# Attention values computed transposed in column halves, with the output norm's weights moved onto w_out's rows

## The chip, the cores and the metric

The kernel runs on all 8 cores of one Trainium2 chip. Each core computes the block for 128 of the 1024 tokens (two requests of 512 tokens, four cores each) with no exchange between cores: keys and values of the whole request are computed again on each of its four cores. The metric is the device time of the slowest core in microseconds (us); lower is better. Before the change the median of three runs was 196.0 us (194.82, 196.0 and 217.12).

## The reference, cut to what matters

```python
h = rms_norm(x, norm_attn_g); proj = h @ w_in          # 1024 -> 768 + 1536 columns
# group A: 8 query heads over 2 key/value heads, RMS-normed q/k, axial rotary, all 512 keys
ya = global_gqa_attention(qa, ka, va)                  # softmax(q k^T / 8) v
# group B: 8 heads, window of 8 rows x 16 columns, learned relative bias
yb = neighbourhood_attention(qb, kb, vb, nat_rel_bias, rows)
y = concat([rms_norm(ya, out_norm_a_g), rms_norm(yb, out_norm_b_g)])
x = x + y @ w_out                                      # 1024 x 1024
u = square(relu(rms_norm(x, norm_mlp_g) @ w_up))       # 1024 -> 4096
x = x + u @ w_down                                     # 4096 -> 1024
out = rms_norm(x, final_norm_g)
```

All inputs are fp32. The two output norms each divide by the root mean square over 512 columns, so they need one number per token, and multiply each column by a gain.

## The kernel before, in words

**Precision.** The large products run in fp32r, which keeps fewer bits than fp32. Each operand is split into a high part (a cast to fp32r) and a low part (the rest, also fp32r), and each product is three matmuls: high by high, high by low, low by high (`three`, lines 536 to 538). The transposes, the products of the probabilities with the values (lines 649 and 662) and the sums over partitions (line 595) run in plain fp32. The trace shows each plain fp32 product as two load-and-matmul pairs (so the four products of `values_b` are 8 instructions), and each transpose as one.

**Weights.** 88 pieces of 512 KB or so, each 128 rows by 1024 columns, come from HBM in a fixed order over SyncE's queue (`load_piece`, line 491) into 13 ring slots, 8 slots that lie over attention's buffers and 6 slots that lie over x. ScalarE casts a piece to its high part (`split`, line 855, 8 slots `w_hi`), VectorE subtracts to get the low part (line 1064). For the last three pieces of w_out (`LO_ON_POOL`) GpSimd does it (line 1375). TensorE counts used pieces in `w_used`, on which loads and casts wait.

**Order.** Each engine's instructions stand in an order written out by hand, and semaphores tie them together. After the projections (0 to 50 us) come the last value projection pieces woven with group B's scores (50 to 64), the rest of attention (64 to 84), the output product (84 to 96), and the MLP (96 to 188), the last being 64 pieces of w_up and w_down.

**Attention.** There are 8 pairs of heads, 0 to 3 in group B and 4 to 7 in group A. For each, TensorE computes scores (`scores`, two heads at once on the two 64-row halves of the array), VectorE takes row maxima (`row_max`; lines 1183 and 1190), ScalarE exponentials with their row sums (`exponent`; lines 929 and 933). TensorE transposes the probabilities in 12 blocks (`turn_probs`, line 637; two PSUM banks in turn), and ScalarE (even blocks) and VectorE (odd blocks) copy them out (`keep_turned`, lines 945 and 1203). Then come the value products: `values_b` (line 649) and `values_a` (line 662). The stationary operand is a 128x128 block of transposed probabilities, the moving one a 128x64 block of values; the result has the 128 tokens on the partitions and 64 columns per head.

**From attention to w_out.** VectorE multiplies the result by the inverse row sums as it leaves PSUM (`head_out`, line 1219, into `y`). ScalarE squares and sums `y` for the norm (`square_y`, `root_y`). TensorE turns `y` (`turn_y`, line 736), ScalarE and VectorE write the high and low parts of the turned `y` times the gain (`yT_high`, line 962, `yT_low`, line 1226). TensorE multiplies by w_out: group B's four pieces (`out_b`), then group A's in two column halves. The norms' factors are per token and are applied when the products are added to x (lines 1267 and 1282), and the sum is turned for the MLP (`turn_x1`, line 769; `x1T_high`, line 1002; line 1289).

Of the kernel before, what the change touches and what calls it, by code (L numbers as in the profile page):

```python
# [70 lines left out]
LO_ON_POOL = [OUT + 5, OUT + 6, OUT + 7]  # L71
# [48 lines left out]
YT_BANKS = ((6, 6), (6, 7))  # L120
# [25 lines left out]


def lo_count(n):

    return sum((m in LO_ON_POOL) == (n in LO_ON_POOL) for m in range(n + 1))  # L150

# [15 lines left out]
def shape_constants(q):  # L167
# [14 lines left out]
    return rope  # L182

# [25 lines left out]
def encoder_program(nc, xkv_in, x_in, w_in, bias_c, final_gain, w_out, w_up, w_down, tables_c,  # L209
                    ident_c, y_out):  # L210
    with ExitStack() as ctx:
# [88 lines left out]
        y_ms = sb("y_ms", [P, 2])  # L300
# [24 lines left out]
        lo_dve = sem("lo_dve")  # L325
        lo_pool = sem("lo_pool")
# [31 lines left out]
        y_turned = sem("y_turned")  # L358
# [68 lines left out]
        def turned_block(banks, j):  # L427

            k = j % 2 if banks[0] != banks[1] else j
            return ps[banks[j // 2]][:, k * P:(k + 1) * P]  # L430

# [3 lines left out]

        def last_of_bank(banks, j):

            return 3 if banks[j // 2] == banks[1] else 1
# [34 lines left out]
        pj_q, pj_kv = pj[:, 0:AH * HD], pj[:, AH * HD:]  # L473

# [5 lines left out]
        def _(sp):  # L480
# [52 lines left out]
        def _(pe):  # L533
# [6 lines left out]
            def wait_piece(n):  # L540
                pe.wait_ge(lo_pool if n in LO_ON_POOL else lo_dve, lo_count(n))

# [98 lines left out]
            def values_b(p):  # L641

                wait_turned_sb(pe, p)
                if p == 0:
                    pe.wait_ge(vb_ready, 2)
                for half in range(2):
                    h = 2 * p + half
                    for t in range(2):
                        mm = nc.tensor.matmul(ps[Y_BANKS[GRP_B]][:, h * HD:(h + 1) * HD],
                                              turned[:, p % T_SLOTS, tok(2 * half + t)],  # L650
                                              vb[:, t, h * HD:(h + 1) * HD], start=(t == 0), stop=(t == 1))
                mm.then_inc(values_done, 1)

            def values_a(j):

                for half in range(2):
                    b = BH // 2 + 2 * j + half
                    wait_turned_sb(pe, b)
                    h = half * (AH // KVH) + j
                    for t in range(TILES):  # L660
                        v0 = t * KV + (KVH + half) * HD
                        mm = nc.tensor.matmul(ps[Y_BANKS[GRP_A]][:, h * HD:(h + 1) * HD],  # L662
                                              turned[:, b % T_SLOTS, tok(t)], pj_kv[:, v0:v0 + HD], start=(t == 0),
                                              stop=(t == TILES - 1))
                    mm.then_inc(values_done, 1)
# [60 lines left out]
            pe.wait_ge(probs_ready, BH + 4)  # L726
            scores(7)
# [3 lines left out]

            def turn_y(g):
                pe.wait_ge(y_written, g + 1)
                for j in range(4):
                    k = yT_block(g, j)
                    mm = nc.tensor.transpose(turned_block(YT_BANKS[g], j), y[:, k * P:(k + 1) * P], ident[:, :])
                mm.then_inc(y_turned, 1)
# [6 lines left out]
            def out_b(j):  # L744
                wait_piece(OUT + j)
                pe.wait_ge(yT_lo_ready, j + 1)
# [26 lines left out]
            for h in range(HALVES):  # L773
                for j in range(4):
                    wait_piece(OUT + 4 + j)
                    pe.wait_ge(yT_lo_ready, 4 + j + 1)
# [71 lines left out]
        def _(act):  # L848
            def split(n):
# [5 lines left out]
                nc.scalar.copy(hi(n), raw(n)).then_inc(hi_split, 1)  # L855
# [90 lines left out]

            def square_y(g):
                act.wait_ge(y_written, g + 1)
                nc.scalar.activation(square[:, g, :], y[:, half_cols(1 - g)], ACT.Square,
                                     accum_out=y_ms[:, g:g + 1]).then_inc(y_ms_ready, 1)  # L950

            def root_y(g):

                act.wait_ge(y_ms_ready, g + 1)
                nc.scalar.activation(y_rms[:, g:g + 1], y_ms[:, g:g + 1], ACT.Sqrt, bias=eps[:, 0:1],
                                     scale=1.0 / BANK).then_inc(y_rms_ready, 1)

            def yT_high(g):
                act.wait_ge(y_turned, g + 1)
                for j in range(4):  # L960
                    k = yT_block(g, j)
                    nc.scalar.mul(yT_hi[:, k, :], turned_block(YT_BANKS[g], j),
                                  gains[:, 0, k:k + 1]).then_inc(yT_hi_ready, 1)

            exponents(0)
# [5 lines left out]
            split(OUT)  # L971
# [9 lines left out]
            exponent(12)  # L981
            keep_turned(6)
            exponent(13)
            split(OUT + 4)
            square_y(GRP_B)
            exponent(14)
            keep_turned(8)
            exponent(15)
            act.wait_ge(tables_landed, 16)
            yT_high(GRP_B)  # L990
            keep_turned(10)
            root_y(GRP_B)
            splits(OUT + 5, OUT + 8)
# [439 lines left out]
```

## Time and profile before

| What | Value |
|---|---|
| Three runs, median | 196.0 us |
| The profiled execution's own time | 196.24 us |
| Its span, slowest core | 194.5 us (eight cores: 193.1 to 194.5) |
| Granted TensorE clock, mean of each core | 0.990 to 0.999 |
| TensorE matmul busy | 181.9 us, 94% |
| VectorE busy | 152.8 us, 79% |
| ScalarE busy | 146.6 us, 75% |
| GpSimd busy | 12.3 us, 6% |
| HBM read | 51.85 MB, 269 GB/s over the span |

The profiled execution took 1.7 us more than its span; that is what lies around the first and last instruction. The table gives averages over stages with different limits, so the stage that a change touches has to be read by itself, from the timeline of each engine.

### The profile page before, as it was taken

How to read it: one execution, taken by the hardware profiler on the slowest of the kernel's cores; microseconds unless marked ns; L12 is line 12 of the kernel's file. 1: busy time of each engine (PE TensorE's matmuls, PEld its weight loads, DVE VectorE, ACT ScalarE, POOL GpSimd, SP SyncE). 2: the span in 40 equal slices, each digit the busy share in tenths (PEclk: the TensorE clock that was granted, in tenths of full speed). 3: DMA queues.
4: the chain of work that ended last, by engine and by line, in shares of the span. 5: the costliest groups of instructions: out<-in, count | busy, mean ns of one | idle time of the engine just before them, and what ended most of it. 6: DMA issues, size and time to landing. Idle time of an engine off the chain costs nothing.

```text
span 194.5 us, 2737 instructions; the slowest of 8 cores (193.1 to 194.5 us)
## 1 busy us (share of the span) xinstructions
PE 181.9 (94%) x980; PEld 150.7 (78%) x980; DVE 152.8 (79%) x208; ACT 146.6 (75%) x231; POOL 12.3 (6%) x13
## 2 busy tenths in 40 slices
PE   7679689999999999999999999999999999999980
PEld 7679358778868788988687888888888888888880
DVE  0469694699793989718999999999969999599521
ACT  3778564987829896989369999998789777996112
POOL 0000001400000000067000000000000000000130
PEclk9999999999999999999999999999999999999997
DMA  5999999999999999307999999999999999991003
GB/s 134 265 314 251 324 333 282 339 284 312 332 342 301 297 305 410 143 0 175 309 270 336 340 292 334 321 349 329 295 322 322 372 319 320 325 350 53 0 3 108
DMA packets 16158, 52.56 MB, mean 270 GB/s; under 512 B 1680, under 2 KB 2064, under 8 KB 16144
## 3 DMA queue, kind: packets, MB, share of 16 engines
q1 hardware_dynamic: 16144, 52.38, 84.7%
q8 instruction: 8, 0.13, 0.3%
q14 instruction: 6, 0.05, 0.1%
HBM read 51.85 MB, written 0.52 MB: 269 GB/s over the span
## 4 chain that ended last, share of the span: by engine, by line
PE 69%; DVE 9%; DMA 8%; ACT 7%; issue 3%; SPq 2%; ACTq 0%; DVEq 0%
PE ps L536 18%; PE ps L538 17%; PE ps L537 17%; DMA w_raw<-w_in 8%; DVE w_lo L1064 5%; PE ps L576 5%; PE ps L662 3%; PE ps L580 3%; ACT w_hi L855 2%; SPq L491 2%; PE ps L792 2%; PE ps L637 2%; DVE x_sq L1074 1%; ACT probs L933 1%; PE ps L605 1%
## 5 line engine op out<-in xcount | busy, mean ns | idle before, releaser
L1064 DVE TENSOR_TENSOR w_lo<-w_raw,w_hi 128x1024 fp32r<-128x1024 f32 (+1 forms) x63 | 70.1, 1145 | 7.5 <-ACT w_hi L855 6.8
L855 ACT CAST w_hi<-w_raw 128x1024 fp32r<-128x1024 f32 (+1 forms) x66 | 62.2, 980 | 9.3 <-DMA w_raw<-w_in 5.6
L1064 DVE TENSOR_TENSOR late_lo<-late_raw,w_hi 128x1024 fp32r<-128x1024 f32 x24 | 28.0, 1222 | 4.3 <-ACT w_hi L855 4.2
L536 PE MATMUL ps<-w_hi,uT_hi 128*128 128x512 f32 (+1 forms) x72 | 26.7, 371 | 0.0
L538 PE MATMUL ps<-w_hi,uT_lo 128*128 128x512 f32 (+1 forms) x72 | 26.4, 367 | 0.0
L855 ACT CAST w_hi<-late_raw 128x1024 fp32r<-128x1024 f32 x24 | 24.2, 1056 | 2.4 <-PE ps L538 2.4
L536 PE MATMUL ps<-w_hi,x1T_hi 128*128 128x512 f32 x64 | 25.4, 397 | 0.0
L538 PE MATMUL ps<-w_hi,x1T_lo 128*128 128x512 f32 x64 | 25.0, 390 | 0.0
L537 PE MATMUL ps<-w_lo,x1T_hi 128*128 128x512 f32 x42 | 16.4, 390 | 0.0
L537 PE MATMUL ps<-late_lo,uT_hi 128*128 128x512 f32 (+1 forms) x44 | 15.9, 362 | 0.0
L538 PEld LDWEIGHTS ps<-w_hi,uT_lo 128*128 128x128 f32 x72 | 13.5, 188 | 2.4
L536 PEld LDWEIGHTS ps<-w_hi,uT_hi 128*128 128x128 f32 x72 | 13.5, 188 | 2.3
L536 PEld LDWEIGHTS ps<-w_hi,x1T_hi 128*128 128x128 f32 x64 | 12.0, 188 | 2.9 <-DVE w_lo L1064 0.3
L538 PEld LDWEIGHTS ps<-w_hi,x1T_lo 128*128 128x128 f32 x64 | 12.0, 188 | 2.6
L1078 DVE SCALAR_TENSOR_TENSOR x_lo<-w_raw,x_hi 128x512 fp32r<-128x512 f32 x8 | 6.0, 751 | 9.4 <-ACT x_hi L869 9.4
L580 PE MATMUL ps<-w_lo,x_hi 128*128 128x512 f32 x32 | 10.4, 406 | 1.4 <-DVE w_lo L1064 1.2
L576 PE MATMUL ps<-w_hi,x_hi 128*128 128x512 f32 x32 | 10.2, 401 | 1.2 <-ACT w_hi L855 1.1
L537 PE MATMUL ps<-w_lo,uT_hi 128*128 128x512 f32 (+1 forms) x28 | 10.5, 374 | 0.0
L1375 POOL TENSOR_TENSOR w_lo<-w_raw,w_hi 128x1024 fp32r<-128x1024 f32 x3 | 7.1, 2406 | 47.9 <-ACT w_hi L855 47.9
L576 PE MATMUL ps<-w_hi,x_lo 128*128 128x512 f32 x32 | 9.9, 392 | 0.0
L869 ACT ACTIVATE x_hi<-w_raw 128x512 fp32r<-128x512 f32 x8 | 5.7, 718 | 5.1 <-DMA w_raw<-xkv 5.1
L580 PEld LDWEIGHTS ps<-w_lo,x_hi 128*128 128x128 f32 x32 | 5.9, 188 | 4.4 <-DVE w_lo L1064 3.3
(147 smaller groups left out, 334.0 us busy)
## 6 DMA issues: line engine op xcount, KB each, us to landing
w_raw<-w_up SPq DMA_DIRECT2D x21, 512.0 KB, 16.2
late_raw<-w_down SPq DMA_DIRECT2D x19, 512.0 KB, 14.7
w_raw<-w_in SPq DMA_DIRECT2D x16, 512.0 KB, 16.9
w_raw<-w_down SPq DMA_DIRECT2D x13, 512.0 KB, 17.5
w_raw<-w_out SPq DMA_DIRECT2D x8, 512.0 KB, 17.8
w_raw<-xkv SPq DMA_DIRECT2D x8, 384.5 KB, 9.6
early_raw<-w_up SPq DMA_DIRECT2D x6, 512.0 KB, 12.8
late_raw<-w_up SPq DMA_DIRECT2D x5, 512.0 KB, 10.7
```

Source lines behind the costliest of these rows:

```text
L491: sp.dma_start(dst, src).then_inc(landed(n)[0], 16)
L536: nc.tensor.matmul(out, a_hi, b_hi, start=first, stop=False, skip_group_check=shared)
L537: nc.tensor.matmul(out, a_hi, b_lo, start=False, stop=False, skip_group_check=shared)
L538: return nc.tensor.matmul(out, a_lo, b_hi, start=False, stop=last, skip_group_check=shared)
L576: nc.tensor.matmul(ps[bank][:, :], x[:, k, tok(t)], hi(n)[:, c0:c0 + BANK], start=first and x is x_hi, stop=False)
L580: mm = nc.tensor.matmul(ps[bank][:, :], x_hi[:, k, tok(t)], lo(n)[:, c0:c0 + BANK], start=False, stop=last)
L662: mm = nc.tensor.matmul(ps[Y_BANKS[GRP_A]][:, h * HD:(h + 1) * HD], turned[:, b % T_SLOTS, tok(t)], pj_kv[:, v0:v0 + HD], start=(t == 0), ...
L855: nc.scalar.copy(hi(n), raw(n)).then_inc(hi_split, 1)
L869: nc.scalar.mul(x_hi[:, k, :], x_raw(k), x_gain(k)).then_inc(x_hi_ready, 1)
L1064: nc.vector.tensor_tensor(lo(n), raw(n), hi(n).bitcast(F32), ALU.subtract).then_inc(lo_dve, 1)
L1078: nc.vector.scalar_tensor_tensor(x_lo[:, k, :], x_raw(k), x_gain(k), x_hi[:, k, :].bitcast(F32), ALU.mult, ALU.subtract).then_inc(x_lo_rea ...
L1375: nc.gpsimd.tensor_tensor(lo(n), raw(n), hi(n).bitcast(F32), ALU.subtract).then_inc(lo_pool, 1)
```

## The change

Six edits, all between the scores and the output product:

- The value products swap their operands: the values (128x64) are stationary and the turned probabilities (128x128) are moving, so the result comes out transposed, 64 head dimensions by 128 tokens. The two heads of a pair go to the two halves of the partitions (`head_rows(half)`), that is, to the two column halves of the array, in alternation. To pair the heads so, w_out's rows and the gains are put in another order on the host (`paired_heads`).
- `turn_y` goes. As the tokens now lie along the free axis, the inverse row sums have to be there too: VectorE widens them (`widen_inverses`), TensorE transposes them (`scale_rows`, 4 transposes for each group), ScalarE copies them to SBUF (`keep_scale`), VectorE multiplies (`scale_y`).
- The square sums for the norms now run over partitions: ScalarE squares, TensorE sums with 4 products by a column of ones for each group (`mean_square`).
- The gains go onto w_out's rows as they are split: ScalarE's cast becomes a multiply by a per-partition factor, VectorE's subtraction one that multiplies first. High and low parts of the turned `y` become one ScalarE copy and one VectorE subtraction for each group, from SBUF.
- GpSimd computes no low parts any more; VectorE does w_out's last three too.
- Two casts of w_out and their low parts stand ahead of the exponentials of pair 0 and the low parts of q; the other six are spread. x's rows are loaded after w_out instead of before. `scores(6)` and `scores(7)` stand earlier on TensorE.

```diff
-LO_ON_POOL = [OUT + 5, OUT + 6, OUT + 7]
-YT_BANKS = ((6, 6), (6, 7))
+SCALE_BANKS, Y_STAT_BANKS = (7, 6), T_BANKS
...
-            sp.dma_start(x1[:, :], x_in).then_inc(tok_landed, 16)
             for n in range(OUT, UP[0]):
                 load_piece(n)
+            sp.dma_start(x1[:, :], x_in).then_inc(tok_landed, 16)
...
             def values_b(p):
...
+                for t in range(2):
+                    for half in range(2):
+                        h = 2 * p + half
+                        mm = nc.tensor.matmul(ps[Y_BANKS[GRP_B]][head_rows(half), tok(p)], vb[:, t, h * HD:(h + 1) * HD],
+                                              turned[:, p % T_SLOTS, tok(2 * half + t)], start=(t == 0), stop=(t == 1))
+                mm.then_inc(values_done, 1)
+
+            def values_a(j):
+
+                if j == 0:
+                    pe.wait_ge(scale_kept, GRP_B + 1)
                 for half in range(2):
...
+                    wait_turned_sb(pe, BH // 2 + 2 * j + half)
+                for t in range(TILES):
+                    for half in range(2):
+                        b = BH // 2 + 2 * j + half
                         v0 = t * KV + (KVH + half) * HD
+                        mm = nc.tensor.matmul(ps[Y_BANKS[GRP_A]][head_rows(half), tok(j)], pj_kv[:, v0:v0 + HD],
+                                              turned[:, b % T_SLOTS, tok(t)], start=(t == 0), stop=(t == TILES - 1))
...
+            def scale_rows(g):
+
+                pe.wait_ge(linv_wide_ready, g + 1)
+                if g == GRP_A:
+                    pe.wait_ge(y_written, GRP_B + 1)
+                for i in range(4):
+                    mm = nc.tensor.transpose(ps[SCALE_BANKS[g]][:, tok(i)], square[:, g, tok(i)], ident[:, :])
+                mm.then_inc(scales_done, 1)
+
+            def mean_square(g):
+
+                pe.wait_ge(y_sq_ready, g + 1)
+                for i in range(4):
+                    mm = nc.tensor.matmul(ps[Y_STAT_BANKS[g]][:, 0:1], square[:, g, tok(i)], ones[:, 0:1],
+                                          start=(i == 0), stop=(i == 3))
+                mm.then_inc(y_ms_ready, 1)
...
             turn_probs(4)
+            pe.wait_ge(probs_ready, BH + 2)
+            scores(6)
             turn_probs(5)
             values_b(2)
+            scale_rows(GRP_B)
             values_b(3)
-            pe.wait_ge(probs_ready, BH + 2)
-            scores(6)
+            pe.wait_ge(probs_ready, BH + 4)
+            scores(7)
...
-            turn_y(GRP_B)
             turn_probs(10)
             turn_probs(11)
             values_a(2)
+            scale_rows(GRP_A)
             values_a(3)
             out_b(0)
             out_b(1)
-            turn_y(GRP_A)
+            mean_square(GRP_B)
             out_b(2)
             out_b(3)
+            mean_square(GRP_A)
...
-                nc.scalar.copy(hi(n), raw(n)).then_inc(hi_split, 1)
+                if OUT <= n < UP[0]:
+                    ins = nc.scalar.mul(hi(n), raw(n), out_row_gain(n))
...
+            act.wait_ge(tables_landed, 16)
+            splits(OUT, OUT + 2)
             exponents(0)
             exponents(1)
             keep_turned(0)
...
+                if OUT <= n < UP[0]:
+                    ins = nc.vector.scalar_tensor_tensor(lo(n), raw(n), out_row_gain(n), hi(n).bitcast(F32), ALU.mult,
+                                                         ALU.subtract)
...
             row_maxes(3)
             row_maxes(4)
-            split(OUT)
-            row_max(10)
+            invert_sums(GRP_B)
             keep_turned(3)
-            row_max(11)
-            split(OUT + 1)
+            widen_inverses(GRP_B)
+            row_maxes(5)
+            split(OUT + 2)
             keep_turned(5)
-            splits(OUT + 2, OUT + 4)
             row_maxes(6)
+            split(OUT + 3)
+            row_maxes(7)
             keep_turned(7)
-            head_out(GRP_B)
-            row_maxes(7)
+            scale_y(GRP_B)
+            split(OUT + 4)
             keep_turned(9)
...
+            invert_sums(GRP_A)
+            widen_inverses(GRP_A)
             keep_turned(11)
             yT_low(GRP_B)
-            head_out(GRP_A)
+            split(OUT + 5)
+            scale_y(GRP_A)
             yT_low(GRP_A)
+            splits(OUT + 6, OUT + 8)
             split(UP[0])
```

## Rows read from the trace of the kernel before

**Rows 1.** Busy time by stretch: engine busy (instructions), granted clock, DMA share, GB/s.
```profile
core 0: us, PE busy (x) PEld busy (x) DVE busy (x) ACT busy (x) POOL busy (x), PEclk, DMA share, GB/s
...
66.00:76.00 10.00, 9.86 (x81) 8.28 (x80) 9.40 (x13) 7.92 (x18) 0.00 (x0) 1.00 0.99 333
76.00:85.00 9.00, 8.94 (x72) 8.26 (x73) 6.14 (x12) 8.97 (x20) 0.89 (x1) 1.00 0.41 160
85.00:95.00 10.00, 9.69 (x46) 7.75 (x45) 6.36 (x12) 6.77 (x12) 6.25 (x3) 1.00 0.64 154
95.00:115.00 20.00, 20.00 (x96) 16.20 (x95) 19.50 (x28) 17.87 (x29) 0.00 (x0) 1.00 0.99 318
```

**Rows 2.** Timeline of TensorE's matmuls: start, duration, count, shape, idle before.
```profile
64.50 0.40 PE L623 MATMUL ps<-kT_hi,qT_lo 64*128 64x512 f32 x2
64.83 0.66 PE L637 MATMUL ps<-ident,probs 128*128 128x128 f32 x4
65.32 1.00 PE L649 MATMUL ps<-vb,turned 128*128 128x64 f32 x8
66.25 0.50 PE L619 MATMUL ps<-kT_hi,qT_hi 64*128 64x512 f32 x2
66.59 0.39 PE L621 MATMUL ps<-kT_lo,qT_hi 64*128 64x512 f32 x2
66.82 0.40 PE L623 MATMUL ps<-kT_hi,qT_lo 64*128 64x512 f32 x2
...
76.06 1.25 PE L637 MATMUL ps<-ident,probs 128*128 128x128 f32 x8 [0.21 <-ACT turned L945]
...
80.53 3.68 PE L662 MATMUL ps<-pj,turned 128*128 128x64 f32 x32
84.02 0.48 PE L536 MATMUL ps<-w_hi,yT_hi 128*128 128x512 f32 x1
...
86.86 0.60 PE L736 MATMUL ps<-ident,y 128*128 128x128 f32 x4
87.21 0.48 PE L536 MATMUL ps<-w_hi,yT_hi 128*128 128x512 f32 x1
...
94.59 0.44 PE L769 MATMUL ps<-ident,x 128*128 128x128 f32 x2 [0.31 <-DVE x L1282]
```

**Rows 3.** One line's instructions (warm-up, L549): duration ns min/median/max.
```profile
L549 PEld LDWEIGHTS ps<-ones x16: 287/333/333, 1.0 to 4.2; 128*128 128x128 f32 x16
```

**Rows 4.** Timeline of TensorE at the warm-up.
```profile
1.03 3.78 PE L549 MATMUL ps<-ones 128*128 128x128 f32 x16 [1.03 <-POOL ones L1362]
```

**Rows 5.** Groups of instructions, 50 to 100 us: count, busy us, mean ns, idle before.
```profile
L662 PEld LDWEIGHTS ps<-pj,turned 128*128 128x128 f32 x64 | 7.4, 192 | 0.0
```

**Rows 6.** The chain of waits at x's sums: start, us, what.
```profile
31.64 0.80 PE ps L595 x8
```

**Rows 7.** Timeline of VectorE.
```profile
62.04 0.69 DVE L1164 SCALAR_TENSOR_TENSOR qT_lo<-ps,qT_hi 128x512 fp32r<-128x512 f32 x1 [2.27 <-ACT qT_hi L909]
...
65.19 1.28 DVE L1183 TENSOR_REDUCE negmax<-ps 128x1 f32<-128x512 f32 x2
...
69.32 1.22 DVE L1064 TENSOR_TENSOR w_lo<-w_raw,w_hi 128x1024 fp32r<-128x1024 f32 x1
...
80.78 0.69 DVE L1203 COPY turned<-ps 128x512 f32<-128x512 f32 x1 [1.12 <-PE ps L637]
...
89.60 2.73 DVE L1064 TENSOR_TENSOR w_lo<-w_raw,w_hi 128x1024 fp32r<-128x1024 f32 x1 [0.33 <-ACT w_hi L855]
```

**Rows 8.** Timeline of ScalarE.
```profile
57.32 0.51 ACT L929 ACTIVATE probs<-sB,negmax 128x256 f32<-128x256 f32 x1 [4.28 <-DVE negmax L1190]
...
80.85 0.64 ACT L945 COPY turned<-ps 128x512 f32<-128x512 f32 x1
81.51 1.28 ACT L955 ACT_TABLE_LOAD   x1
```

**Rows 9.** Timeline of GpSimd between 50 and 100 us.
```profile
84.11 7.14 POOL L1375 TENSOR_TENSOR w_lo<-w_raw,w_hi 128x1024 fp32r<-128x1024 f32 x3 [47.90 <-ACT w_hi L855]
```

**Rows 10.** DMA issues between 38.3 and 38.5 us: count, KB each, us to landing.
```profile
x<-x_rows SPq DMA_DIRECT2D x1, 512.0 KB, 15.1
w_raw<-w_out SPq DMA_DIRECT2D x1, 512.0 KB, 15.8
```

**Rows 11.** Timeline of SyncE's queue.
```profile
37.60 0.73 SPq L516 DMA_DIRECT2D x<-x_rows  x1
38.37 9.47 SPq L491 DMA_DIRECT2D w_raw<-w_out  x8
...
85.68 0.33 SPq L491 DMA_DIRECT2D w_raw<-w_up  x1
```

More of the change, by code:

```diff
@@ L182, in shape_constants, with paired_heads @@
     return rope
+def paired_heads(rows):
+    half = rows[:AH * HD].reshape(KVH, AH // KVH, HD, *rows.shape[1:]).swapaxes(0, 1)
+    return np.concatenate([half.reshape(AH * HD, *rows.shape[1:]), rows[AH * HD:]])
 def tables_layout(rope, qk_gains, row_gains):
@@ L473, in encoder_program, with out_row_gain @@
         pj_q, pj_kv = pj[:, 0:AH * HD], pj[:, AH * HD:]
+        def out_row_gain(n):
+            k = yT_block((n - OUT) // 4, (n - OUT) % 4)
+            return gains[:, 0, k:k + 1]
         def wait_turned_sb(eng, block):
@@ L645, in values_b @@
                     pe.wait_ge(vb_ready, 2)
[L646 to L651, printed above, removed]
+                for t in range(2):
[3 more added lines that the diff above has]
+                                              turned[:, p % T_SLOTS, tok(2 * half + t)], start=(t == 0), stop=(t == 1))
@@ L730, in _ @@
             values_a(1)
[L732 to L737, printed above, removed]
             def out_product(g, j, h):
@@ L1221, in yT_low, with widen_inverses @@
-            def yT_low(g):
-                for j in range(4):
-                    k = yT_block(g, j)
-                    dve.wait_ge(yT_hi_ready, 4 * g + last_of_bank(YT_BANKS[g], j) + 1)
-                    nc.vector.scalar_tensor_tensor(yT_lo[:, k, :], turned_block(YT_BANKS[g], j),
-                                                   gains[:, 0, k:k + 1], yT_hi[:, k, :].bitcast(F32), ALU.mult,
-                                                   ALU.subtract).then_inc(yT_lo_ready, 1)
+            def widen_inverses(g):
+                dve.wait_ge(linv_ready, g + 1)
+                nc.vector.tensor_copy(square[:, g, :].rearrange("p (h d) -> p h d", d=HD),
+                                      over(linv[:, g * BH:(g + 1) * BH], 2, HD)).then_inc(linv_wide_ready, 1)
@@ new lines, in scale_y @@
+            def scale_y(g):
+                dve.wait_ge(values_done, (BH // 2, BLOCKS)[g])
+                dve.wait_ge(scale_kept, g + 1)
+                nc.vector.tensor_tensor(y[:, half_cols(1 - g)], ps[Y_BANKS[g]][:, :], square[:, 2 + g, :],
+                                        ALU.mult).then_inc(y_written, 1)
+            def yT_low(g):
+                cols = slice(4 * (1 - g), 4 * (2 - g))
+                dve.wait_ge(yT_hi_ready, g + 1)
+                nc.vector.tensor_tensor(flat(yT_lo[:, cols, :]), y[:, half_cols(1 - g)],
+                                        flat(yT_hi[:, cols, :]).bitcast(F32), ALU.subtract).then_inc(yT_lo_ready, 1)
@@ L1369, in _ @@
                 tabs_ready, 1)
-            def split(n):
-                if n not in LO_ON_POOL:
-                    return
-                pool.wait_ge(hi_split, n + 1)
-                nc.gpsimd.tensor_tensor(lo(n), raw(n), hi(n).bitcast(F32), ALU.subtract).then_inc(lo_pool, 1)
-            for n in range(OUT, UP[0]):
-                split(n)
             pool.wait_ge(out_gain_landed, 16)
@@ L1405 @@
     w = {n: np.asarray(inputs[n])[0] for n in ("w_in", "w_out", "w_up", "w_down")}
+    w["w_out"] = paired_heads(w["w_out"])
     bias = np.asarray(inputs["nat_rel_bias"])[0]
```

105 lines of the change are left out of this document (42 added, 63 removed).

## The prediction, made before the changed kernel ran

> **What bounds the kernel now.** I read the busy time by stretch first. TensorE is busy for 9.86 of 10 us, 8.94 of 9, 9.69 of 10 and 20.00 of 20 in the four stretches from 66 to 115 us, at a granted clock of 1.00, that is at 2.4 GHz [rows 1]. So attention's second half, the output product and the MLP are all paced by TensorE, and a microsecond it saves before 96 us moves everything behind it, if the others keep up. ScalarE is as full between 76 and 85 us (8.97 of 9), VectorE between 66 and 76 (9.40 of 10) [rows 1]: the change must be walked on them too. DMA is at 0.41 between 76 and 85 us, because the ring is full until w_out's first piece is used; the next load goes out at 85.68 us [rows 1, 11]. It is released by that same product, so an earlier output product starts DMA earlier by as much, and the MLP keeps its distance to its loads.
>
> **TensorE, term by term.** *Value products.* 32 instructions take from 80.53 to 84.02 us, 0.109 us each [rows 2]; `values_b` and `values_a` have 96 in all, 10.5 us. Each loads 128 columns and streams 64. What sets 0.109? `mean_square`'s like, x's sums, load 128 columns and stream one in 0.10 each (8 in 0.80 us) [rows 6]. So streaming one or 64 columns costs about the same and the load sets the pace. And 128 streamed columns? In the warm-up 16 instructions that load 128 and stream 128 take 3.78 us, 0.236 each, with loads recorded at 333 ns where those of the values take 192 [rows 3 to 5]; scaled by that, 0.136, an upper end for load and stream together. After the change an instruction loads 64 columns and streams 128, and neighbours go to different halves of the array. The nearest row for two halves at work together is the scores': two 512-column matmuls on row halves start 0.23 us apart as a pair (66.59 to 66.82) [rows 2], as long as one would take. If column halves pair as well, an instruction costs half of 0.11, 0.055; if not, 0.109 as now, at worst the 0.136. I take 0.055, as the row-half row is the nearest: 96 x (0.109 - 0.055) = -5.2 us. Ends: +2.6 and -5.2.
>
> *Changes of array shape.* The last score matmul (64.50) is followed by the transpose after 0.33 us, where one follows another after 0.23 (66.59 to 66.82) [rows 2]: a change between row halves and the full array costs 0.10. I count 7 such changes from pair 4's scores to the output product before, and 21 after, since every `values` block now stands between full-array transposes. 14 x 0.10 = +1.4 us; ends 0 and, if two drains are paid for each, +2.8.
>
> *Transposes.* `turn_y(B)` goes (4 transposes, 0.46 with its surroundings), `scale_rows` for B and A come (8 at 0.115, 0.9): +0.4. Two short waits on copies and exponentials, 0.21 us and some like it before later transposes [rows 2], some 0.6 in all, should go with the new order. Sum up to the first output product: -5.2 + 1.4 + 0.4 - 0.6 = -4.0, from 84.02 to 80.0 us.
>
> *Sums for the norm.* `mean_square` is 8 instructions for each group, and both stand between output products, on the path: 16 x 0.10 = +1.6. `turn_y(A)` goes, 0.35 (86.86 to 87.21), and the wait of 0.31 ahead of the first turn of x1 [rows 2]. Behind the output product's start: +0.95.
>
> **VectorE.** From 64.5 us to the end of `keep_turned(11)` its new order holds five pairs of row maxima (0.69 for the 256-wide one, 1.2 each for four 512-wide ones), five copies of turned blocks (0.6), three low parts (1.15), two inversions (0.19), two widenings (0.6, by a copy of 512 columns) and one scaling (0.6) [rows 7]: 0.7 + 4.8 + 3.0 + 3.5 + 0.4 + 1.2 + 0.6 = 14.2 us, so it ends at 78.7 if it never waits. It waits for the exponentials of pair 3, and once or twice for a turned block, by my walk 0.9 us together: 79.6. Before, that copy ended at 81.4 [rows 7]. Then TensorE still owes `scale_rows(A)` and `values_a(3)`, 0.5 + 1.0: the first output product starts at 81.1, not 80.0. This is the term that I let decide: -2.9 instead of -4.0. `yT_low(B)` is done by 80.2.
>
> The two low parts put ahead of q's (2.3 us) fall into a VectorE gap of 2.27 us [rows 7], so nothing; the form that multiplies first may make them 0.1 longer each, and then q's low part is 0.2 late. The other three that GpSimd gives back stand behind `scale_y(A)` and are ready near 86 us, product A near 89. GpSimd's three took 7.14 us, and VectorE's low part beside them 2.73 instead of 1.22 [rows 7, 9]; it ends one instruction before x1's sums, which is where the 0.31 us wait came from, and goes.
>
> **ScalarE.** The two casts ahead of the first exponential fall into a gap of 4.28 us that ends at 57.32 [rows 8]. Are the pieces there? x's rows, issued at 37.60, landed 15.1 us later, at 52.7; the first piece of w_out 15.8 us after 38.37, at 54.2 [rows 10, 11]. With x moved behind, w_out's pieces each take the place before: 52.7 and 54.2. The casts end near 55.3, with 2 us to spare; without that move they would end at 56.5, still covered. x's rows, now last, are needed near 88 us. In the rest ScalarE loses two casts and the small yT writes, gains two `keep_scale`, and walks `keep_turned(10)` to 78.5 instead of 81.3: it doesn't decide. Each multiplying cast may cost 0.1 more; 8 x 0.1 lies in slack. New is that `root_y(B)`, with a table load of 1.28 us [rows 8], waits for `mean_square(B)` at some 85 us and stands ahead of w_up's first cast, which is done at 87.5 for a product at 94: covered, and before it stood at 89.5.
>
> **Sum.** -2.9 + 0.95 = -1.95 us, against the profiled execution's 196.24 us: 194.3. That execution is 0.24 us above the median of the runs, 196.0, so 194.1 there. The MLP is untouched.
>
> **A rule against it.** In these rows loads and matmuls overlap: 32 pairs take 3.49 us, 0.109 each, while a load alone is recorded with 0.19 [rows 2, 5]. The Trainium skill (TensorE: Matmul & The Clock Gate, The mechanism) says that a weight load overlaps matmuls in flight only if its row group differs; here both halves use all 128 rows. This trace's overlap speaks against a strict reading. The mechanism is rival 4. On shape changes the skill (TensorEngine Tiling (Array Packing), Key Properties) says that a change of tiling mode drains TensorE; the 0.10 us rows agree.
>
> **Rivals.**
> 1. *Switches and VectorE cost nothing* (faster). If the halves pair and a change to column halves is free, and VectorE doesn't hold the last block, the sum is -5.2 + 0.4 - 0.6 + 0.95 = -4.45: 191.6. For it: VectorE's plain work ends at 78.7. Against: 0.10 us at each row-half change.
> 2. *The column halves don't pair.* Value products stay at 10.5 us, and the rest is 1.4 + 0.4 - 0.6 + 0.95 = +2.15: 198.2, and 200.8 at 0.136. For it: the two instructions of one fp32 product follow each other on the same half, and no row shows column halves at work.
> 3. *ScalarE and VectorE pass the wait round.* Transposes alternate between two banks, and each must be copied out; every value block now ends sooner and TensorE waits for copies and exponentials. If VectorE waits 2 us more, the gain is gone: 196.0. For it: both are 90 to 100% full in their stretch.
> 4. *Loads are not hidden* (slower). If a load of 64 columns (half of 0.109) stands in line with 0.109 of streaming, an instruction is 0.16: 96 x 0.055 = +5.2 on top of rival 2, 203.4. It decides from 0.127 us an instruction on, where 96 x 0.018 = 1.7 and rival 2's 2.15 make the 3.9 us that are 2%. Against: the overlap above.
>
> **Chances.** Forecast 0.48 (193.0 to 195.3), rival 1 0.18, rival 2 0.16, rival 3 0.11, rival 4 0.07. A measurement of this kernel tells about 2% from no change. Under 192.1: rival 1 and 0.02 of the forecast, 0.20. Over 199.9: rival 4 and 0.03 of rival 2's upper end, 0.10. The rest, 0.70, is within 2%. The range leaves out rival 4, rival 2's upper part and what lies below rival 1's sum by more than 0.3: 191.3 to 198.5.
>
> **What would show it.** Value instructions 0.055 us apart in `values_a` (a block of 16 in 0.9 instead of 1.75), or 0.107; 0.10 us ahead of and behind each block; the first output product at 81.1; an idle row of TensorE before `values_a(3)` released by VectorE's copy; 0.8 us for each `mean_square`; w_up's first product at 94.5 instead of 96.5; no VectorE low part over 1.3 us near 89; no ScalarE wait for w_out's landing before 57. The forecast is wrong if TensorE's idle time between 66 and 82 exceeds 2 us, or if the MLP, whose TensorE was full, takes another length.

## The result, and the profile after

The changed kernel took 193.72 us (median of 6 runs, 193.43 to 194.16), the kernel before 195.19 us (6 runs). The ratio is 0.9923 with a 95% interval of 0.9905 to 0.9940: faster by 0.8%, 1.5 us. That is clear of noise and within the 2% band. Forecast were 194.1 us and -1.95 us. Ratios go by fast runs: a few runs, 217.12 us of the kernel before and 215.24 us of a later set of the changed kernel among them, are some 10% longer, and the latter shows a granted clock of 0.81 to 0.93 on one die.

The timeline of TensorE's matmuls in the changed kernel (start, duration, count, shape, idle before), where the rows answer to [rows 2]. This view and those below are of each run's slowest core, unless another is named:

```profile
63.28 0.40 PE L616 MATMUL ps<-kT_hi,qT_hi 64*128 64x512 f32 x2
...
64.08 0.66 PE L634 MATMUL ps<-ident,probs 128*128 128x128 f32 x4
64.66 0.66 PE L646 MATMUL ps<-turned,vb 128*64 128x128 f32 x8
65.25 0.50 PE L616 MATMUL ps<-kT_hi,qT_hi 64*128 64x512 f32 x2
...
68.79 0.66 PE L634 MATMUL ps<-ident,probs 128*128 128x128 f32 x4
...
71.14 0.49 PE L616 MATMUL ps<-kT_hi,qT_hi 64*128 64x512 f32 x2
...
72.04 1.09 PE L634 MATMUL ps<-ident,probs 128*128 128x128 f32 x8
73.06 1.09 PE L660 MATMUL ps<-turned,pj 128*64 128x128 f32 x16
74.08 0.65 PE L634 MATMUL ps<-ident,probs 128*128 128x128 f32 x4
75.18 0.63 PE L634 MATMUL ps<-ident,probs 128*128 128x128 f32 x4 [0.44 <-DVE turned L1224]
...
76.77 0.65 PE L634 MATMUL ps<-ident,probs 128*128 128x128 f32 x4
77.57 0.63 PE L634 MATMUL ps<-ident,probs 128*128 128x128 f32 x4 [0.15 <-DVE turned L1224]
...
80.77 0.50 PE L533 MATMUL ps<-w_hi,yT_hi 128*128 128x512 f32 x1
...
83.62 0.95 PE L678 MATMUL ps<-ones,square 128*128 128x1 f32 x8
84.43 0.49 PE L533 MATMUL ps<-w_hi,yT_hi 128*128 128x512 f32 x1
...
94.17 0.39 PE L533 MATMUL ps<-w_hi,x1T_hi 128*128 128x512 f32 x1
```

A value block of 16 instructions now takes 1.02 us (73.06 to 74.08), where 32 took 3.49 [rows 2]. The two idle notes at line 634 are the new waits: the transposes of blocks 9 and 11 wait for VectorE's copies of blocks 7 and 9, which free their PSUM bank. An idle note counts from the modelled end of the matmul before, so starts tell more: the eight transposes around each wait take 1.66 us (74.08 to 75.74) and 1.36 us (76.77 to 78.13) up to the next block, where eight undisturbed ones take 1.02 (72.04 to 73.06). The two waits cost 1.0 us together. The norm's sums (line 678) take 0.81 us of the path, and the first output product starts at 80.77.

The three landmarks that I compare from here on are the first score matmul of pair 4 (63.28 here), the first output product (80.77) and the MLP's first product (94.17). Each stage's length, from start to start, is read so on all eight cores of each profile; the table gives the median, and the cores of one kernel differ by 0.05 us at most.

| Kernel | pair 4's scores to output product | to the MLP's first product | sum against before |
|---|---|---|---|
| before | 19.98 | 12.46 | |
| changed | 17.49 | 13.41 | -1.54 |
| value products half by half | 18.62 | 13.42 | -0.40 |
| fewer changes of shape | 17.25 | 13.40 | -1.79 |
| one product of four in the sums | 17.49 | 12.00 | -2.95 |
| small parts alone | 19.17 | 11.97 | -1.30 |
| no GpSimd alone | 19.99 | 12.82 | +0.37 |
| casts sooner, GpSimd kept | 19.97 | 11.97 | -0.50 |
| fewer changes, one low part later | 16.84 | 13.40 | -2.20 |
| the same, squares folded | 16.84 | 12.31 | -3.29 |
| the same, two low parts later | 16.83 | 12.31 | -3.30 |

The MLP, from the start of its first product to that of TensorE's last matmul, is 92.1 us in every one of them. So the time that a stage gains is what the kernel gains, as long as TensorE sets the pace there: the stage sum of -1.54 us stands beside -1.5 us in the runs. The profiled spans differ by more, 194.5 and 192.1 us. 0.75 us of that lies ahead of pair 4's scores, where the cores of one kernel already differ by over 1 us (the first transposes of the scores' operands start between 48.6 and 49.9 us in the kernel before, between 47.7 and 49.1 in the changed one).

The busy time by stretch, which answers to [rows 1], shows where the bound is now:

```profile
core 3: us, PE busy (x) PEld busy (x) DVE busy (x) ACT busy (x) POOL busy (x), PEclk, DMA share, GB/s
66.00:76.00 10.00, 9.56 (x90) 6.70 (x90) 9.16 (x14) 9.70 (x23) 0.00 (x0) 1.00 0.97 297
76.00:85.00 9.00, 8.85 (x83) 7.19 (x80) 7.85 (x11) 7.24 (x12) 0.00 (x0) 1.00 0.48 159
```

Between 66 and 76 us ScalarE is now the fullest (9.70 of 10; before it was 7.92), and TensorE has gone from 9.86 to 9.56. The windows don't hold quite the same work: pair 4's scores started at 64.03 there and start at 63.28 here. The granted clock is 1.00 as before, 2.4 GHz.

### The profile page after: what moved, and what is told of

Its sections match the earlier page's. It is cut to its first block, busy times and chain, and to the rows that moved or that the text cites. A ratio compares the mean times of both kernels' runs of the same rounds, so it can differ in the third digit from the quotient of the medians.

```text
span 192.1 us, 2763 instructions; the slowest of 8 cores (191.0 to 192.1 us)
## 1 busy us (share of the span) xinstructions
PE 180.9 (94%) x996; PEld 147.0 (77%) x996; DVE 155.1 (81%) x207; ACT 147.5 (77%) x225; POOL 5.2 (3%) x10
## 4 chain that ended last, share of the span: by engine, by line
PE 75%; DMA 9%; DVE 7%; ACT 3%; SPq 3%; issue 2%; ACTq 0%
PE ps L533 20%; PE ps L535 19%; PE ps L534 19%; DMA w_raw<-w_in 9%; PE ps L573 5%; SPq L488 3%; PE ps L577 3%; PE ps L802 2%; DVE negmax L1204 2%; PE ps L634 1%; DVE w_lo L1081 1%; DVE turned L1224 1%; ACT w_hi L868 1%; DVE w_lo L1084 1%; PE ps L602 1%
## 5 line engine op out<-in xcount | busy, mean ns | idle before, releaser
L1084 DVE TENSOR_TENSOR w_lo<-w_raw,w_hi 128x1024 fp32r<-128x1024 f32 (+1 forms) x58 | 62.5, 1109 | 7.5 <-ACT w_hi L868 6.7
L868 ACT CAST w_hi<-w_raw 128x1024 fp32r<-128x1024 f32 (+1 forms) x58 | 54.1, 965 | 7.9 <-DMA w_raw<-w_in 4.4
L534 PE MATMUL ps<-w_lo,uT_hi 128*128 128x512 f32 (+1 forms) x28 | 10.5, 374 | 0.0
L1081 DVE SCALAR_TENSOR_TENSOR w_lo<-w_raw,tables,w_hi 128x1024 fp32r<-128x1024 f32 x8 | 10.1, 1277 | 0.0
L534 PEld LDWEIGHTS ps<-late_lo,uT_hi 128*128 128x128 f32 x44 | 8.3, 188 | 1.4
```

The costliest lines, as they stand in the source:

```text
L534: nc.tensor.matmul(out, a_hi, b_lo, start=False, stop=False, skip_group_check=shared)
L868: ins = nc.scalar.copy(hi(n), raw(n))
L1081: ins = nc.vector.scalar_tensor_tensor(lo(n), raw(n), out_row_gain(n), hi(n).bitcast(F32), ALU.mult, ALU.subtract)
L1084: ins = nc.vector.tensor_tensor(lo(n), raw(n), hi(n).bitcast(F32), ALU.subtract)
```

## The experiments

**Are the column halves what pays?** In the changed kernel the products of a block alternate between the halves; this run puts all of one half first, in `values_a` as shown and in `values_b` likewise.

```diff
-                for t in range(TILES):
-                    for half in range(2):
+                for half in range(2):
+                    for t in range(TILES):
                         b = BH // 2 + 2 * j + half
```

> The changed kernel with one thing undone: in each value product block all products of one column half come first, then all of the other, instead of in alternation. Theory P (neighbours on different column halves run at once, which is where the gain comes from): a block of 16 instructions of values_a goes from 0.86 us plus a change of shape to about 1.6 us or more, 96 instructions cost 0.05 us more each, +4 to +5 us at the first output product, and the kernel ends near 198 us, slower than the one before. Theory L (64-column loads and streams are cheap by themselves, pairing does nothing): no change, 193.7 us.

Measured: 195.04 us, ratio 0.9975 (0.9957 to 0.9992) to the kernel before; 18.62 us up to the output product, 1.13 more than the changed kernel. TensorE's timeline in this run:

```profile
73.39 1.58 PE L660 MATMUL ps<-turned,pj 128*64 128x128 f32 x16
74.90 1.22 PE L634 MATMUL ps<-ident,probs 128*128 128x128 f32 x8
```

The block of 16 takes 1.51 us instead of 1.02, so neighbours on different halves do run at once. But that is 0.03 us an instruction in `values_a` and nothing in `values_b` (a block of 8 stays at 0.59), and not 0.05. Within the block the single starts are 0.109 us apart at first, then two instructions start within 0.109, then again one: the second half's first product starts beside the first half's fifth. Four instructions in a row on one half, as in `values_b`, are hidden so in full, eight are not. Theory P is right on the mechanism, and its size was too large. The four blocks of `values_a` take 2.0 us more of TensorE (4 x 0.49), and 0.8 of it came out of the waits: the eight transposes behind the first block take 1.15 us here instead of 1.66, and those behind the second 1.02 instead of 1.36. The stage grew by 1.1 us and not by 4 to 5.

**What does a change of array shape cost?** The scale transposes move next to the other transposes:

```diff
-            values_b(2)
             scale_rows(GRP_B)
+            values_b(2)
             values_b(3)
...
-            values_a(2)
             scale_rows(GRP_A)
+            values_a(2)
             values_a(3)
```

> The changed kernel with the four transposes of each scale_rows moved one value block ahead, next to turn_probs, so that value blocks 2 and 3 of each group stand together: four changes between the full array and column halves fewer. Theory S (each such change costs TensorE 0.16 us, more than the 0.10 of the row halves): 0.64 us fewer on TensorE, of which a wait for VectorE's or ScalarE's copies may eat half; 193.1 to 193.4 us. Theory R (0.10 each, or hidden): 0.4 us at most or nothing.

Measured: 193.85 us, ratio 0.9924 (0.9901 to 0.9946); 17.25 us, so 0.24 less, of the 0.64 that theory S has due. The run time alone can't tell it from the changed kernel. TensorE's timeline, on core 0:

```profile
67.34 0.66 PE L634 MATMUL ps<-ident,probs 128*128 128x128 f32 x4
...
69.38 0.51 PE L616 MATMUL ps<-kT_hi,qT_hi 64*128 64x512 f32 x2
...
71.31 1.09 PE L660 MATMUL ps<-turned,pj 128*64 128x128 f32 x16
72.46 0.63 PE L634 MATMUL ps<-ident,probs 128*128 128x128 f32 x4
73.72 0.63 PE L634 MATMUL ps<-ident,probs 128*128 128x128 f32 x4 [0.64 <-DVE turned L1224]
...
76.59 0.66 PE L671 MATMUL ps<-ident,square 128*128 128x128 f32 x4
77.18 1.97 PE L660 MATMUL ps<-turned,pj 128*64 128x128 f32 x32
```

In group B nothing waits, and there the price can be read by itself: four transposes, the four scale transposes and two value blocks take 2.04 us (67.34 to 69.38), and 2.35 in the changed kernel (68.79 to 71.14). That is 0.31 us for two changes, 0.15 each, so theory S has the price nearly right and four changes are some 0.6 us. The rest came back as waiting: block 8's transposes start 1.15 us behind the value block (71.31 to 72.46) instead of 1.02, and block 9's 1.26 us behind block 8's instead of 1.10. The experiment with one low part moved, further down, removes a part of these waits.

**What do the norm's sums cost?** This run leaves out three of the four products in each `mean_square`, so its norms use a quarter of the columns.

```diff
-                for i in range(4):
+                for i in range(1):
                     mm = nc.tensor.matmul(ps[Y_STAT_BANKS[g]][:, 0:1], square[:, g, tok(i)], ones[:, 0:1],
-                                          start=(i == 0), stop=(i == 3))
+                                          start=True, stop=True)
```

> The changed kernel with only one of the four products in each mean_square, so the norms' sums are over a quarter of the columns: 12 of 16 TensorE instructions of those sums left out. Theory T (TensorE is the bound from the output product on, so the sums are paid in full): 12 x 0.10 = 1.2 us less, 192.5 us. Rival (x1's additions on VectorE or the square roots on ScalarE end last there): no more than 0.3 us.

Measured: 192.36 us, ratio 0.9837 (0.9816 to 0.9859). The stage behind the output product's start goes from 13.41 to 12.00: 1.41 us for 12 instructions, 0.12 each. The sums lie on the path in full, as theory T has it.

**How much is due to the small parts alone?** The kernel before, with w_out's low parts all on VectorE, the casts and low parts of w_out at the changed kernel's places or near them, and x's rows loaded after w_out. Value products, `turn_y` and norm stay, and so does the place of the later scores. The diff shows the switches and ScalarE's part; VectorE's low parts move likewise.

```diff
-LO_ON_POOL = [OUT + 5, OUT + 6, OUT + 7]
+LO_ON_POOL = []
...
+            splits(OUT, OUT + 2)
             exponents(0)
...
-            split(OUT)
+            split(OUT + 2)
...
-            splits(OUT + 2, OUT + 4)
+            split(OUT + 4)
             exponent(12)
```

> The kernel before with the small parts alone: w_out's low parts all on VectorE, two casts of w_out ahead of the first exponential and the others spread, x's rows loaded after w_out; value products, turn_y and the norm as before. Theory T (TensorE was the bound and these parts only clear waits of 0.3 to 0.9 us around it): -0.2 to -0.6 us against the kernel before. Rival C (the gain of the change is mostly theirs): -1.2 us or more. Rival D (VectorE, full with three more low parts, becomes late): +0.5 us or more.

Measured: 194.00 us, ratio 0.9939 (0.9921 to 0.9956), 1.2 us of the change's 1.5. The rival that gives them most of the gain is right. The stages say 19.17 and 11.97, -0.81 and -0.49. TensorE's timeline:

```profile
75.41 1.09 PE L637 MATMUL ps<-ident,probs 128*128 128x128 f32 x8
76.34 1.90 PE L662 MATMUL ps<-pj,turned 128*128 128x64 f32 x16
78.07 0.61 PE L736 MATMUL ps<-ident,y 128*128 128x128 f32 x4
78.51 1.04 PE L637 MATMUL ps<-ident,probs 128*128 128x128 f32 x8
79.39 3.68 PE L662 MATMUL ps<-pj,turned 128*128 128x64 f32 x32
```

The eight transposes at 75.41 carry no idle note and take 0.93 us to the next block; in [rows 2] they begin after 0.21 us of idleness and are 1.25 long. The busy share hid the rest: a matmul waiting for its operand inside a run of eight is drawn as a longer group. From start to start the kernel before loses 0.28 us ahead of these transposes, 0.15 among them, 0.12 at `turn_y(B)` and 0.21 among the eight behind it, which are all but 0.05 of the 0.81.

**Which of the small parts?** Two runs take them apart. The first changes only who computes the low parts:

```diff
-LO_ON_POOL = [OUT + 5, OUT + 6, OUT + 7]
+LO_ON_POOL = []
...
             head_out(GRP_A)
+            split(OUT + 5)
             yT_low(GRP_A)
+            splits(OUT + 6, OUT + 8)
```

> The kernel before with one thing changed: GpSimd computes no low parts, VectorE computes w_out's last three itself, one before and two behind the low parts of group A's turned y. The kernel before took 19.98 us from pair 4's scores to the first output product and 12.46 from there to the MLP's first product; with all the small parts of the change together (the preceding run) it was 19.17 and 11.97. Theory Q (the 0.49 us behind the output product come from GpSimd's work, beside which VectorE's low part took 2.73 us): 19.98 and 11.97, and about -0.5 us in all. Rival (they come from the casts): 12.4 or more, no gain.

Measured: 196.44 us, ratio 1.0017 (0.9996 to 1.0038). The stage behind the output product is longer, 12.82 us. VectorE and TensorE there:

```profile
89.72 3.49 DVE L1064 TENSOR_TENSOR w_lo<-w_raw,w_hi 128x1024 fp32r<-128x1024 f32 x3
...
95.47 0.44 PE L769 MATMUL ps<-ident,x 128*128 128x128 f32 x2 [0.64 <-DVE x L1284]
```

Without GpSimd no low part is stretched, but three of them stand ahead of x1's additions. They take 3.49 us, more than the stretched one's 2.73 [rows 7], and TensorE's idle note ahead of x1's first turn is 0.64 us instead of 0.31. Theory Q's forecast fails, but the run takes away the stretching and puts two low parts in its place, so it doesn't clear GpSimd. The second run moves the casts and leaves GpSimd its three (the diff is that of the small parts alone, without the edit of `LO_ON_POOL` and without the last three low parts on VectorE):

> The kernel before with the casts and low parts of w_out sooner and x's rows loaded later, but GpSimd keeps its three low parts. Theory Q: 19.17 us from pair 4's scores to the first output product, as with all small parts (0.8 us are waits of TensorE for exponentials and copies that stood behind casts on ScalarE and low parts on VectorE), and 12.4 us behind it; -0.8 us in all. Rival: both parts are needed for either gain, and each stage stays within 0.2 us of the kernel before.

Measured: 195.85 us, ratio 0.9977 (0.9954 to 1.0001); stages 19.97 and 11.97. Moving the casts is enough for the 0.49 us behind the output product, and the 0.81 ahead of it need both:

```profile
79.58 0.63 PE L637 MATMUL ps<-ident,probs 128*128 128x128 f32 x4 [0.61 <-DVE turned L1204]
```

```profile
76.58 2.26 DVE L1065 TENSOR_TENSOR w_lo<-w_raw,w_hi 128x1024 fp32r<-128x1024 f32 x1
...
79.36 1.21 DVE L1065 TENSOR_TENSOR w_lo<-w_raw,w_hi 128x1024 fp32r<-128x1024 f32 x1
...
89.15 1.23 DVE L1065 TENSOR_TENSOR w_lo<-w_raw,w_hi 128x1024 fp32r<-128x1024 f32 x1 [0.32 <-ACT w_hi L855]
```

```profile
75.40 2.35 POOL L1376 TENSOR_TENSOR w_lo<-w_raw,w_hi 128x1024 fp32r<-128x1024 f32 x1 [39.72 <-ACT w_hi L855]
82.88 4.74 POOL L1376 TENSOR_TENSOR w_lo<-w_raw,w_hi 128x1024 fp32r<-128x1024 f32 x2 [5.12 <-ACT w_hi L855]
```

The first fence is TensorE, the second VectorE, the third GpSimd of that run. Moved up, GpSimd's first low part (75.40 to 77.75) now meets VectorE's at 76.58, which takes 2.26 us instead of 1.21, and the copy behind it, for which TensorE waits, is late by 0.61. From start to start this costs TensorE 0.80 us, all that the sooner casts had given. The stretching is the one that [rows 7, 9] show near 90 us; the sooner casts only move it, and giving the work back to VectorE removes it.

They also show what the 0.49 us are. GpSimd is now done at 87.62, and VectorE's low part at 89.15 takes 1.23 us instead of 2.73. The addition to x that x1's first turn needs ends 9.5 us behind the first output product here, 10.5 in the kernel before and 10.9 in the run without GpSimd, and TensorE is ready for it at 10.1. So in the kernel before that wait is due to the low part stretched beside GpSimd's: with one unstretched low part at that place, as here, or two, as with all the small parts, TensorE doesn't wait. Rival and theory are each half right.

**What holds TensorE in attention now?** The run with fewer changes of shape, and VectorE's low part of piece OUT + 4 later:

```diff
             scale_y(GRP_B)
-            split(OUT + 4)
             keep_turned(9)
...
             yT_low(GRP_B)
-            split(OUT + 5)
+            split(OUT + 4)
             scale_y(GRP_A)
             yT_low(GRP_A)
-            splits(OUT + 6, OUT + 8)
+            splits(OUT + 5, OUT + 8)
```

> The changed kernel with the scale transposes next to turn_probs (four changes of array shape fewer; alone that gave 17.25 us instead of 17.49 from pair 4's scores to the first output product, where 0.64 fewer were due) and VectorE's low part of w_out's piece OUT + 4 moved from ahead of keep_turned(9) to behind keep_turned(11). Theory V (the rest was eaten by TensorE waiting for VectorE's copies of turned blocks 7 and 9): about 16.8 us, 0.4 less than with the first edit alone. Rival (ScalarE's exponentials of pair 7 and its copies hold TensorE in VectorE's place): 17.2 us, nothing gained.

Measured: 193.70 us, ratio 0.9881 (0.9856 to 0.9907); 16.84 us, 0.41 less than with the first edit alone. Theory V is right for the copy of block 9, which the transposes of block 11 need; the idle note of 0.64 us ahead of block 9's transposes, for the copy of block 7, stays.

**A version that beats both.** On top of that, VectorE adds the four blocks of squares, and TensorE sums once for each group. On VectorE the two reductions stand between the low parts of w_out's last pieces, one of which moves ahead of group A's low part (not shown):

```diff
+                nc.vector.reduce_sum(square[:, 2 + g, 0:P], square[:, g, :].rearrange("p (j q) -> p q j", q=P),
+                                     AX_X).then_inc(y_folded, 1)
...
-                for i in range(4):
-                    mm = nc.tensor.matmul(ps[Y_STAT_BANKS[g]][:, 0:1], square[:, g, tok(i)], ones[:, 0:1],
-                                          start=(i == 0), stop=(i == 3))
+                mm = nc.tensor.matmul(ps[Y_STAT_BANKS[g]][:, 0:1], square[:, 2 + g, 0:P], ones[:, 0:1],
+                                      start=True, stop=True)
...
             out_b(2)
             out_b(3)
+            mean_square(GRP_B)
             mean_square(GRP_A)
...
+            splits(UP[0], UP[0] + 2)
             root_y(GRP_B)
-            splits(UP[0], UP[0] + 2)
             root_y(GRP_A)
```

> The kernel of the preceding run, and the norms' sums cheaper on TensorE: VectorE first adds the four 128-column blocks of squares with one reduction for each group, TensorE then needs one product (2 instructions) for each group instead of four, and both stand behind group B's last output product. Theory T (TensorE is the bound from the output product on): 12 instructions of 0.10 us fewer, 12.2 us instead of 13.41 from the first output product to the MLP's first, 192.0 to 192.4 us in all, better than both kernels. Rival (VectorE's two reductions of 0.6 us each or ScalarE's root, now later, delay x1 by as much): no gain.

Measured: 192.71 us, ratio 0.9826 (0.9804 to 0.9847); 12.31 us behind the output product's start, 1.1 less. Leaving out as many instructions gave 1.41 us above, so 0.3 came back: the reductions take 1.05 to 1.09 us and not 0.6, the two sums take 0.55 us instead of twice 0.14, and x1's first turn is 0.1 late. The changed kernel and this version once more, on one chip:

> The changed kernel once more, beside the two versions built on it, to compare them on one chip. 17.49 us from pair 4's scores to the first output product, 13.41 from there to the MLP's first product; 0.992 of the kernel before.

> The version with the scale transposes beside turn_probs, one low part behind keep_turned(11) and the squares folded on VectorE, once more on the same chip: 16.84 and 12.31 us, 1.75 us less than the changed kernel, 0.983 of the kernel before.

Measured: the changed kernel 194.08 us, ratio 0.9918 (0.9895 to 0.9940), stages 17.48 and 13.41; the version with folded squares 192.30 us, 0.9839 (0.9824 to 0.9853), stages 16.84 and 12.31. The intervals lie apart.

**Is VectorE's copy the last wait?**

```diff
             row_maxes(6)
-            split(OUT + 3)
             row_maxes(7)
             keep_turned(7)
             scale_y(GRP_B)
+            split(OUT + 3)
             keep_turned(9)
```

> The preceding version with VectorE's low part of w_out's piece OUT + 3 moved from ahead of the row maxima of pair 7 to behind scale_y of group B. Theory V (TensorE's wait of 0.64 us ahead of the transposes of block 9 is for VectorE's copy of block 7, which stands behind that low part): 16.2 to 16.4 us instead of 16.84, 0.5 us less in all. Rival (ScalarE, with exponentials and copies in the same stretch, holds TensorE within 0.1 us of where it is): 16.8 us, nothing gained.

Measured: 192.08 us, ratio 0.9828 (0.9809 to 0.9846), 16.83 us. Nothing gained, as the rival has it, and TensorE's timeline names the next in line:

```profile
74.76 1.09 PE L661 MATMUL ps<-turned,pj 128*64 128x128 f32 x16
76.63 1.06 PE L635 MATMUL ps<-ident,probs 128*128 128x128 f32 x8 [0.78 <-ACT turned L959]
```

The wait for VectorE ahead of block 9 is gone, and one of 0.78 us for ScalarE's copy stands two blocks later. ScalarE is busy for 4.00 of 4.00 us from 70 to 74 and for 2.60 of 2.60 from there to 76.6; VectorE is nearly as full (4.00 and 2.56). In this version ScalarE holds TensorE in attention, with VectorE close behind.

## Why the prediction was right, and where it wasn't

**Direction, band and total.** 194.1 forecast, 193.72 measured; -1.95 forecast, -1.54 by the stages. The total came out near in part by luck: it was reckoned from 196.0 us, and the kernel before is 195.19 over six runs. Up to the first output product the terms are -5.2 for the products, +2.1 for changes of shape (forecast +1.4), +0.4 for the transposes, -0.8 for waits that went (-0.6) and +1.0 for new ones (+1.1): -2.5, as measured, where -2.9 was forecast. The miss on the shapes is in part made up by those on the waits.

**Value products: right.** A `values_a` block of 16 is 1.02 us, of which 0.15 is the change of shape: 0.054 an instruction, as taken from the row halves, and -5.2 us for 96. The prediction's reading that the load of 128 columns, not the streaming, sets 0.109 isn't borne out: with 64 columns loaded and 128 streamed, one half still starts an instruction each 0.109 us while it works alone. What sets the 0.109 stays open; that two halves work at once halves it.

**Changes of array shape: a term mis-sized.** Forecast +1.4, 0.10 each; it was 0.15 each, +2.1. The experiment on fewer changes reads 0.31 us for two in group B. The block rows agree: four transposes between other shapes take 0.58 us to the next block and eight value instructions 0.59, where 4 x 0.109 is 0.44 and 8 x 0.054 is 0.43. The sum agrees too. The rest of the change moved the stage from 19.17 (small parts alone) to 17.49, -1.68; with -5.2 for the products, +0.4 for eight scale transposes less four of `turn_y(B)`, and +1.0 for the waits at blocks 9 and 11, +2.1 is left for 14 changes. The prediction took only the gap ahead of a new shape, 0.10. The second instruction in the new shape comes late as well, 0.164 us behind the first instead of 0.109. [rows 2] held that part: the four transposes behind the scores take 0.49 us (64.83 to 65.32) and not 0.44.

**VectorE's order as what decides: right in size, not in place.** The prediction put the end of `keep_turned(11)` at 79.6 us with pair 4's scores at 64.03:

```profile
78.24 0.69 DVE L1224 COPY turned<-ps 128x512 f32<-128x512 f32 x1 [0.24 <-PE ps L634]
```

The next instruction starts at 78.84, with pair 4's scores at 63.28: 79.6 on the old clock. But nobody waits for this copy: from 78.13 on TensorE works without a gap, and the forecast's sign, an idle row ahead of `values_a(3)`, is missing. The waits stand earlier, for the copies of blocks 7 and 9. They cost 1.0 us, where the walk took 1.1 off the gain; that the sizes agree is in part luck.

**Waits that go: mis-sized.** I booked -0.6 and -0.31 as side effects. The small parts alone give -0.81 and -0.49, 1.3 us of the change's 1.54. The rest of the change, for which the prediction had -1.04 net, nets -0.24: -1.68 in attention and +1.44 behind it. I did not see this because I made one sum of both edits, and because I priced the waits by their idle notes: the one of 0.31 us stands between starts 0.70 apart (93.89 to 94.59), where 0.23 is usual. Its cause was right, VectorE's low part beside GpSimd's. But taking GpSimd out alone makes that stage 0.36 us longer, since the work goes to VectorE at the same place, and moving the casts alone makes it 0.49 shorter, since GpSimd is then done before.

**The norm's sums: right in size and place.** The stage behind the output product grew by 0.95, as forecast, partly by luck: the sums cost 0.12 an instruction and not 0.10, and the waits that went were 0.49 and not 0.31. From 11.97 with the small parts alone it is +1.44: about 1.6 to 1.9 for the sums less 0.35 for `turn_y(A)`.

**Casts ahead of the exponentials, x's rows, ScalarE: right.** ScalarE in the changed kernel:

```profile
52.16 2.21 ACT L866 ACTIVATE w_hi<-w_raw,tables 128x1024 fp32r<-128x1024 f32 x2
56.56 0.51 ACT L943 ACTIVATE probs<-sB,negmax 128x256 f32<-128x256 f32 x1 [2.19 <-DVE negmax L1211]
```

No wait for a landing, and 2.19 us of the gap are left. The multiplying cast takes 0.1 us more than the plain one (1.15 for 1.05), as bounded. The table load stood at 83.84, ahead of the sums that its root waits for, and w_up's first two casts ran from 85.30: covered. ScalarE didn't decide in the changed kernel, as forecast, but it had less slack than the walk gave it: from 70 to 76.6 us it is busy without a pause (4.00 of 4.00 and 2.60 of 2.60 us), and it is the next wait once VectorE's goes.

**The rivals.** Rival 1 (nothing is lost to shapes and VectorE) failed on both, by 2.1 and 1.0 us. Rival 2 (no pairing) and rival 4 (loads not hidden) fell with the 0.054. That speaks against the rule on row groups in the Trainium skill (TensorE: Matmul & The Clock Gate, The mechanism) as read strictly: both halves use all 128 rows, loads of 137 ns are recorded, and instructions still start 0.054 us apart. Rival 3 (VectorE and ScalarE pass the wait round) is at work in the last experiment; in the changed kernel the new waits came to 1.0 us, as forecast, and not to 2 more.

## What to carry to other kernels

Before a rewrite on the bounding engine, price the waits around it alone: here reordering casts and low parts on the other engines gave 1.3 us in the old kernel, and the rest of the change 0.2 on top of it until its own costs (changes of array shape, four-part sums, a copy behind a low part) were mended, after which it was worth 2 us more than the reordering. Put blocks of one array shape together, since each change costs 0.15 us, three instructions' worth at 0.054. And read a stage by landmarks on one engine, from start to start: they agree within 0.05 us across cores, where the interval of the runs is 0.7 us wide, and they hold the waits that busy shares and idle notes hide.

## What the runs showed of the hardware that was not expected

- Plain fp32 products of 64 loaded and 128 streamed columns on alternating column halves start 0.054 us apart; in order of halves they start 0.109 apart, but the second half's first starts beside the first half's fifth, so four instructions in a row per half cost nothing against alternation (0.59 us for 8) and eight cost 0.5 us (1.51 against 1.02 for 16).
- A change between the full array and column halves cost 0.15 us: the first instruction in the new shape came 0.09 to 0.10 us late, and the second 0.164 us behind it instead of 0.109. The change from row halves to the full array cost the same.
- A low part on VectorE beside one on GpSimd takes 2.26 to 2.73 us instead of 1.21. Moving GpSimd's work moves the place where it hurts.
- A VectorE reduction over four blocks with a stride of 128 elements (in SBUF, 128 sums for each partition) took 1.05 to 1.09 us, where the row maximum over 512 contiguous elements in PSUM takes 0.68. The two differ in source and in number of results too, so no run here shows that it is the stride.
